# RWKV's output-gate products moved from in front of GLA's diagonal to between GLA's chunk states

**Profile.** One profiled execution on the slowest core, in us unless ns is written; L12 is line 12 of the kernel. 1 busy time (PEld: TensorE's weight loads), 2 busy tenths in 40 slices (PEclk: granted clock), 3 DMA queues, 4 the chain that ended last, 5 costly groups with the idle time before them and its releaser, 6 DMA issues. The chain is left out here.

```text
span 3043.9 us, 38396 instructions
## 1 busy us (share of the span) xinstructions
PE 2783.4 (91%) x14780; PEld 2380.5 (78%) x14780; DVE 1540.3 (51%) x2114; ACT 1082.0 (36%) x1500; POOL 205.4 (7%) x205
## 2 busy tenths in 40 slices
PE   7999989999999999869999999949999887699999
PEld 5779867878877798658888888848878776588787
DVE  3536655333355366547777777763232626442333
ACT  2334222222223342225555555532221426231222
POOL 0011200000000122040000000200000011000000
PEclk9998879999999999879999999979999996899999
DMA  4310034143223100338888888852242210251521
GB/s 149 101 48 1 1 97 121 49 128 90 83 72 97 44 1 1 111 104 246 240 238 235 237 236 232 256 156 76 83 121 83 63 40 28 63 139 49 145 66 66
DMA packets 435421, 334.71 MB, mean 110 GB/s; under 512 B 23472, under 2 KB 375728, under 8 KB 435168
## 3 DMA queue, kind: packets, MB, share of 16 engines
q1 hardware_dynamic: 429216, 317.61, 36.3%
q0 software_dynamic: 3008, 10.09, 1.0%
q10 hardware_dynamic: 3072, 5.24, 0.5%
HBM read 322.91 MB, written 9.99 MB: 109 GB/s over the span
## 5 line engine op out<-in xcount | busy, mean ns | idle before, releaser
L2140 PE MATMUL psum<-x_split,gate_up_split 128*128 128x512 f32 x1056 | 416.0, 394 | 14.1 <-DVE h_tok L2250 5.3
L2141 PE MATMUL psum<-x_split,gate_up_split 128*128 128x512 f32 x1056 | 414.8, 393 | 0.0
L2142 PE MATMUL psum<-x_split,gate_up_split 128*128 128x512 f32 x1056 | 414.6, 393 | 0.0
L3343 PE MATMUL psum<-x_slots_split,gate_up_split 128*128 128x320 f32 x1424 | 380.9, 346 | 15.7 <-DVE gate_up_split L3564 12.1
L3344 PE MATMUL psum<-x_slots_split,gate_up_split 128*128 128x160 f32 x1424 | 315.9, 242 | 0.0
L2263 DVE TENSOR_TENSOR arena<-arena,psum 128x512 f32<-128x512 f32 x66 | 45.4, 688 | 516.2 <-ACT arena L2205 516.2
L2473 PE MATMUL psum<-x_split,w_split 128*128 128x512 f32 x1152 | 272.1, 396 | 12.0 <-DVE w_split L2510 6.8
L3343 PEld LDWEIGHTS psum<-x_slots_split,gate_up_split 128*128 128x128 f32 x1424 | 262.6, 190 | 24.4 <-issue 22.5
L2473 PEld LDWEIGHTS psum<-x_split,w_split 128*128 128x128 f32 x1152 | 217.1, 190 | 67.1 <-issue 15.0
L3344 PEld LDWEIGHTS psum<-x_slots_split,gate_up_split 128*128 128x128 f32 x1424 | 266.3, 192 | 1.8
L2205 ACT ACTIVATE arena<-psum 128x512 f32<-128x512 f32 x66 | 39.5, 598 | 623.7 <-PE psum L2142 623.7
(11 more groups left out here) (513 smaller groups left out, 4633.8 us busy)
## 6 DMA issues: line engine op xcount, KB each, us to landing
arena<-in_moe_w_gate SPq DMA_DIRECT2D x91, 512.0 KB, 4.3
arena<-in_moe_w_up SPq DMA_DIRECT2D x91, 512.0 KB, 5.7
arena<-in_moe_w_down SPq DMA_DIRECT2D x176, 256.0 KB, 5.1
arena<-in_ffn_w_gu SPq DMA_DIRECT2D x88, 512.0 KB, 5.4
arena<-in_w_in SPq DMA_DIRECT2D x32, 1024.0 KB, 5.4
arena<-in_ffn_w_down SPq DMA_DIRECT2D x108, 256.0 KB, 5.3
arena<-in_ffn_w_gate SPq DMA_DIRECT2D x22, 512.0 KB, 4.1
arena<-in_ffn_w_up SPq DMA_DIRECT2D x22, 512.0 KB, 5.5
```

Of the source, the lines that this page charges most:

```text
L2140: nc.tensor.matmul(out, w[0], XR[:, 0, k, :], start=k == 0, stop=False)
L2141: nc.tensor.matmul(out, w[0], XR[:, 1, k, :], start=False, stop=False)
L2142: mm = nc.tensor.matmul(out, w[1], XR[:, 0, k, :], start=False, stop=k == DT - 1)
L3343: hi = lambda start, stop: nc.tensor.matmul(out, wt[0], XE[:, k8, :, :].rearrange("p s n -> p (s n)"), start=start, stop=stop)
```

**Starting point.**

| | before |
|---|---|
| median time | 3047.06 us (3 runs, 3032.85 to 3056.24) |
| the profiled execution's own time | 3045.76 us |
| its span in the trace | 3043.9 us |
| TensorE matmul (PE) busy | 2783.4 us, 91% |
| TensorE weight load (PEld) busy | 2380.5 us, 78% |
| VectorE (DVE) busy | 1540.3 us, 51% |
| ScalarE (ACT) busy | 1082.0 us, 36% |
| GpSimd (POOL) busy | 205.4 us, 7% |
| granted TensorE clock, mean | 0.944 of full |

**Task.**

```python
def _rwkv7_mixer(p, ...):
    ...
    g = jax.nn.sigmoid(g_lr) @ g2            # 512x160 @ 160x256
    ...
    o = _group_norm(o, RWKV_LNX_EPS) * hd(lnx_g) + hd(lnx_b)
    o = o + jnp.sum(rh * kh * r_k, -1, keepdims=True) * vh
    return _merge(o) * g, v_first

def _gla_mixer(p, gate_w2, gate_b, norm_g):
    q, k, v, g_lr, r = _split(p, GLA_COLS)
    log_f = jax.nn.log_sigmoid(g_lr @ gate_w2 + gate_b) / GLA_GATE_NORM
    o = _chunked_gated_linear(hd(q) * GLA_KEY ** -0.5, hd(k), hd(v), hd(log_f))
    o = _rms_norm(o, norm_g) * jax.nn.silu(hd(r))
    return _merge(o)

for l in range(DEPTH):                       # 2 layers
    p = h @ w_in[l]
    ya, yb, yc, yd = hgrn2(p), gla(p), rwkv7(p), retnet(p)
    h = layer_norm(alpha * h + concat(ya, yb, yc, yd) @ w_out[l])
    h = layer_norm(alpha * h + (swiglu(h) if l == 0 else moe(h)))
```

**Modification.**

`pe_gate` does one tile at a call instead of all four. The first call keeps the two waits, the last one signals that the gate is ready. The calls go behind GLA's chunk states: tile 0 behind state 0, tile 1 behind state 1, tiles 2 and 3 behind state 2, in front of GLA's last output. The stage is the same code for both layers.

```diff
-    def pe_gate(self):
+    def pe_gate(self, t):
         nc, PS = self.nc, self.k.PS
-        nc.tensor.wait_ge(*self.g2_loaded.at(32))
-        nc.tensor.wait_ge(*self.sa_ready.at(TT - 1))
-        for t in range(TT):
-            o = PS[:, R_PS + t * GROUP:R_PS + (t + 1) * GROUP]
-            nc.tensor.matmul(o, self.g0[:, t * P:(t + 1) * P], self.g2a, start=True, stop=False)
-            mm = nc.tensor.matmul(o, self.g1[:, t * P:(t + 1) * P], self.g2b, start=False, stop=True)
-        mm.then_inc(*self.gate_ready.up())
+        if t == 0:
+            nc.tensor.wait_ge(*self.g2_loaded.at(32))
+            nc.tensor.wait_ge(*self.sa_ready.at(TT - 1))
+        o = PS[:, R_PS + t * GROUP:R_PS + (t + 1) * GROUP]
+        nc.tensor.matmul(o, self.g0[:, t * P:(t + 1) * P], self.g2a, start=True, stop=False)
+        mm = nc.tensor.matmul(o, self.g1[:, t * P:(t + 1) * P], self.g2b, start=False, stop=True)
+        if t == TT - 1:
+            mm.then_inc(*self.gate_ready.up())
...
                 L.pe_level(6)
-                R.pe_gate()
                 L.pe_diagonal()
                 L.pe_turn()
                 L.pe_out(0)
                 L.pe_state(0)
+                R.pe_gate(0)
                 for c in range(1, TT):
                     L.pe_out(c)
                     if c < TT - 1:
                         L.pe_state(c)
+                        R.pe_gate(c)
+                    if c == TT - 2:
+                        R.pe_gate(TT - 1)
```

**Effect.** The kernel now needs 0.62% more time.

The change makes the kernel slower: 3063.85 us against 3043.3 us (medians of 8 runs each), a ratio of 1.0062 with a 95% interval of 1.0039 to 1.0085, some 19 us by the ratio (20.6 us between the medians). The fastest run after (3056.52 us) is slower than the slowest before (3056.24 us). The profiled execution after took 3069.35 us with a span of 3067.5 us, 23.6 us more than before.

The account below looks back on a forecast made before the run. Kernel bound by TensorE (91% busy), the stage ends by a TensorE-VectorE relay. Layer 0 saves 6.7 us or loses 3.5 us by the clock, layer 1 saves 1.1 us; weighed evenly, about 1.5 us saved: 3045.5 us, range 3034 to 3057 us.

Parts of the forecast that it names:

- 2.7 us of the products were hidden: End of mixer stage: of 5.1 us of gate products on TensorE, about 2.7 us hide behind VectorE, some 2.4 us are exposed.
- nothing but the two relays changes: Whole kernel: the change acts in the last 30 us of each layer's mixer stage; the sum counts nothing elsewhere.
- the prediction's worst case of 3053.5 us: Both layers' relays fall to the low clock, moved products run at half speed before GLA's last output: 6.5 us lost.
- VectorE's first state would start up to 3.7 us earlier in layer 0: Layer 0's relay: first state can start after HGRN's gate product, at 392.5 us instead of 396.25 us.
- its other case: Layer 0's relay: clock falls as before, three tiles' products exposed, 3.5 us lost; weighed evenly against the high clock.
- estimate of 2.2 us for a tile: Layer 0's relay: a tile's gate products take 2.2 us if the clock falls, about 1.25 us otherwise.
- the clock in the relay would be as before or better: Layer 0's clock stays high (6.7 us saved) or falls as before (3.5 us lost); layer 1 saves 1.1 us.
- weighed evenly: Layer 0's high-clock and falling-clock cases get equal weight, for about 1.5 us saved in the kernel.
- the runs of before lie further apart than anything the change can do: Whole kernel: runs of before lie 23 us apart, so the range 3034 to 3057 us is mostly that scatter.

**Why the prediction was wrong.**

The change costs 19 us because it empties a place in TensorE's work. Before it, the eight products of a layer stood behind GLA's level 6 (`L.pe_level(6)`), where TensorE would have had to wait for VectorE's last GLA key update; after it, TensorE idles there for 2.1 us, the hole, and the time is lost to the granted clock. The number that shows it: with the products left where the change puts them and a second, unused set put back into the hole of both layers, the kernel took 0.9998 of the time of before (0.9960 to 1.0036), where the change took 1.0062 (1.0039 to 1.0085). With the hole and no product between the chunk states it took 1.0058 (1.0024 to 1.0092). Whether it is the 2.1 us of idle time or the 5 us of products that are gone from the place was not parted: the second set brings back both.

Most of the loss does not fall where the hole is. In the profiled executions the change took 23.6 us more; with the products moved in layer 0 alone, layer 1's stage, whose code is that of before, took 200.3 us instead of 185.0 us, 15.3 us more. Below, the stretch is a layer's mixer stage up to GLA's level 6, which the change leaves as it is, and the relay is the rest, up to GLA's last output.

- *That 2.7 us of the products were hidden, so that only 2.4 us could be gained:* right as arithmetic, and the step that failed all the same. It counted the hidden part as work that may go anywhere at no price. Its price was the clock. The cleanest pair is layer 1 with the move in layer 1 alone and with both holes filled: behind stretches of 169.3 and 169.4 us, at the same clock of 0.95, the relay took 27.5 us at 0.54 with the hole and 20.3 us at 0.92 without. These are one trace each; by the times of its runs the move in layer 1 alone is not clear of noise (1.0021, 0.9994 to 1.0049).
- *That nothing but the two relays changes* (the sum has no term for the rest): the other step that failed, and the larger one. Layer 1's stretch took 176.3 to 177.2 us in all four traces with the hole in layer 0, and 167.2 to 169.4 us in all six without it; with the move in layer 0 alone the kernel took 1.0046 of the time (1.0020 to 1.0072). So the prediction's worst case of 3053.5 us, which looks for the loss only behind the moved products, was too low.
- *That VectorE's first state would start up to 3.7 us earlier in layer 0:* right, 3.3 us (392.96 instead of 396.25 us). The gain was eaten by three tiles of products at half clock between the states, which the prediction had as its other case. Its estimate of 2.2 us for a tile there was good (2.1 us in layer 1 after the change); it gave that case a last output 3.5 us later, and it came 1.3 us later.
- *That the clock in the relay would be as before or better, weighed evenly, and 1.5 us be saved:* the weighing failed in layer 1, where the relay went from 17.8 to 24.5 us; 1.1 us saved, or at worst about 3 us lost, had been counted. As written, the weighing of 6.7 us saved and 3.5 us lost in layer 0, with 1.1 us saved in layer 1, gives 2.7 us and not 1.5 us (1.6 us without layer 1).
- *That the runs of before lie further apart than anything the change can do, so that the range is mostly their scatter:* true by the letter (23.4 us against 19 us), but no ground for the range, which left only some 11 us above the forecast. The change moves the runs to the slow end of that scatter and beyond: all the runs of before on record reach from 3020.89 to 3063.64 us, those after from 3056.52 to 3074.52 us. The scatter goes with the clock: runs of the kernel before at mean clocks of 0.952 and 0.939 took 3023.94 and 3059.75 us.

The hole is not the only thing that goes with a low clock in the relay. In all eight recorded relays with the hole, in five kernels, the clock fell within 9 us behind level 6 and stayed low to the relay's end. But so it did, some 5 us behind level 6, in five of the twelve relays without it. Those five follow a slow stretch (170.2 to 177.2 us) and took 23.1 to 23.4 us; the other seven follow a fast one (167.2 to 169.4 us) and took 16.2 to 20.3 us. Both relays of the change follow a slow stretch and took 24.6 and 24.5 us, so there the hole and the moved products together cost only 1 to 2 us of the relay; the rest of what layer 1 lost came with its slow stretch.

How the hole of layer 0 reaches layer 1's unchanged stretch some 640 us later stays open. A fixed lateness isn't it: 3.0 and 3.3 us of idle time put in front of layer 1 of the kernel before made it 1.0012 (0.9976 to 1.0048) and 1.0006 (0.9981 to 1.0030) of its time, which agrees with what the idle time itself is worth; and 4.3 us of it added to the change did not bring the clock back. That the hole fixes the stage's start to a bad place against the clock's changes is a guess; that was not tried. A slow stretch needs no hole in front of it: layer 0's stretch, the same code in all ten traces, took 176.0 to 177.2 us in six of them and 167.4 to 170.7 us in four, at clocks from 0.89 to 0.96.

The Trainium skill, "TensorE: Matmul & The Clock Gate", section "What's actually happening", says that "the default state is throttled, and activity releases the throttle", and that the point of change is run-variable. The traces agree with the second: the same stretch ran at clocks from 0.89 to 0.96. With the first they agree only in part: 1.00 and 0.50 are the levels between which the clock moves in them, but after the change it stayed at 0.51 through 16.40 us of layer 0 of which TensorE was busy for 16.25 us.

**What to carry to other kernels.**

Work that hides a wait of TensorE isn't free to move: the hole that it leaves can cost more than the work (here 2.1 us of idle time in each of two layers, where 5 us of products had stood, cost 19 us together). Before moving it, look at what TensorE does in the place left empty, and at the granted clock behind it and in later stages; putting unused matmuls into the hole is a quick way to tell a lost clock from a lengthened chain. Where runs scatter by 1% together with their clock, one trace is one throw: compare the same unchanged stretch in several, and compare a changed stretch only behind stretches that went alike.

**What the runs showed of the hardware that was not expected.**

- A TensorE that is busy by its records can still be held at half clock: after the change, 16.25 us of the 16.40 us behind 394.6 us in layer 0 are busy, at 0.51. In the kernel with both holes filled, 18.70 us of 18.70 us are busy at 1.00.
- More work took less time: with 5 us of products added to layer 1 its relay took 18.7 us, where it took 27.5 us with the same products between the states and nothing in the hole.
- A change in one layer went with a lower clock in code that it leaves alone some 640 us later: layer 1's stretch at 0.89 or 0.90 in all four traces with the hole in layer 0, at 0.95 or 0.96 in all six without it.
